# Order of VectorE's work after a gate chunk in five feed-forward blocks: the convolution and token sums ahead of the weight split instead of behind it

## What was changed

On VectorE, after a gate chunk, the convolution (first block only) and the token sums (at the chunks in T_SUMS) now come directly after the evacuation, ahead of `weight_sums` and `ffn_lo` of chunk p + 2. Before, they came behind them. No instruction is added, taken away or resized, and the other engines' programs are as they were.

```diff
                     elif kind == "gate":
                         evacuated(i, p, gate_b[:, :, 1:1 + S])
+                        if i == 0:
+                            dve.wait_ge(f_ready, past(f))
+                            convolved(it)
+                        for j in T_SUMS[i].get(p, []):
+                            token_sums(i, j)
                     elif it < STEPS - 1:
...
                     if kind_at(i, p + 2) == ("up", True):
                         weight_sums(i, p + 2)
                     ffn_lo(i, p + 2)
-                    if kind == "gate" and i == 0:
-                        dve.wait_ge(f_ready, past(f))
-                        convolved(it)
-                    for j in T_SUMS[i].get(p, []):
-                        token_sums(i, j)
                     if p == T_ROUND[i]:
                         token_lo(i, 0)
                         token_lo(i, 1)
```

## What the kernel has to compute

```python
def conv_ffn(n, w_up, conv_w, conv_b, w_down):          # the first of the five
    u, g = jnp.split(n @ w_up, 2, axis=-1)
    gp = jnp.pad(g, ((0, 0), (pad, pad), (0, 0)))
    gc = sum(gp[:, j:j + S] * conv_w[j] for j in range(CONV_WIDTH)) + conv_b
    return (jax.nn.silu(gc) * u) @ w_down

def swiglu(x, w_gate, w_up, w_down):                     # the other four
    return (jax.nn.silu(x @ w_gate) * (x @ w_up)) @ w_down
```

## Where the time went without the edit

| what | before |
|---|---|
| median of 3 runs | 2739.28 us (2738.6 to 2739.3) |
| profiled execution: time, span | 2739.3 us, 2737.5 us |
| TensorE matmul busy | 2708.9 us, 99% of the span |
| VectorE busy | 2098.3 us, 77% |
| ScalarE busy | 1007.1 us, 37% |
| GpSimd busy | 588.7 us, 22% |
| chain that ended last | TensorE 94%, VectorE 3% |
| TensorE's waits for `w_lo` (VectorE), whole span | 8.4 us, 4 times, longest 4.1 us |
| of these in the second feed-forward block, 960 to 1060 us | 6.8 us, 3 times |

### Profiler output for the unedited kernel

How to read it: one execution, slowest core, us unless ns; L and a number is a source line. 1 busy time by engine, 2 the same in 40 slices (tenths; PEclk the granted TensorE clock), 3 DMA queues, 4 the chain that set the end, 5 groups by cost and what they waited for, 6 DMA issues and landing times.

```text
span 2737.5 us, 38306 instructions
## 1 busy us (share of the span) xinstructions
PE 2708.9 (99%) x15572; PEld 2376.3 (87%) x15572; DVE 2098.3 (77%) x2061; ACT 1007.1 (37%) x1083; POOL 588.7 (22%) x314
## 2 busy tenths in 40 slices
PE   9999999999999999999999999999999999999999
PEld 7978889878888888999768899998999988889998
DVE  5778766558777789897575898878988765698884
ACT  4333524334232343333354433334333322243332
POOL 0124014041000382111322311114111142511110
PEclk9999999999999999999999999999999999999999
DMA  4212133222222322323311222232322332222232
GB/s 168 84 71 68 43 108 127 104 77 90 100 104 93 116 85 93 108 93 116 108 47 62 92 97 104 94 122 93 108 104 97 108 108 94 107 81 105 108 106 95
DMA packets 39758, 266.18 MB, mean 97 GB/s; under 512 B 4528, under 2 KB 5808, under 8 KB 8240
## 3 DMA queue, kind: packets, MB, share of 16 engines
q1 hardware_dynamic: 38016, 259.02, 26.7%
q10 hardware_dynamic: 1584, 4.87, 0.5%
HBM read 261.77 MB, written 2.10 MB: 96 GB/s over the span
## 4 chain that ended last, share of the span: by engine, by line
PE 94%; DVE 3%; ACT 1%; POOL 1%; issue 1%; DMA 0%; SPq 0%; POOLq 0%; DVEq 0%; ACTq 0%
PE ps L2023 29%; PE ps L2024 29%; PE ps L2025 29%; PE ps L2253 1%; DVE w_lo L1024 1%; PE ps L2319 1%; PE ps L2350 1%; PE ps L2641 1%; PE ps L2613 1%; PE ps L2275 1%; DVE t_lo L1100 0%; PE ps L2333 0%; ACT w_hi L525 0%; POOL sq L1872 0%; PE ps L2625 0%
## 5 line engine op out<-in xcount | busy, mean ns | idle before, releaser
L525 ACT ACTIVATE w_hi<-stage 128x2048 fp32r<-128x2048 f32 (+1 forms) x241 | 419.9, 1742 | 614.9 <-PE ps L2025 612.3
L2023 PE MATMUL ps<-x_hi,w_hi 128*128 128x512 f32 (+1 forms) x1792 | 643.5, 359 | 2.0 <-DVE w_lo L1203 1.8
L2024 PE MATMUL ps<-x_lo,w_hi 128*128 128x512 f32 (+1 forms) x1792 | 633.6, 354 | 0.0
L2025 PE MATMUL ps<-x_hi,w_lo 128*128 128x512 f32 (+1 forms) x1792 | 633.6, 354 | 0.0
L1024 DVE TENSOR_TENSOR w_lo<-stage,w_hi 128x2048 fp32r<-128x2048 f32 (+1 forms) x241 | 567.6, 2355 | 42.5 <-ACT w_hi L525 42.5
L1901 POOL TENSOR_TENSOR up_b<-up_b,gate_b 128x1024 f32<-128x1024 f32 x50 | 176.3, 3527 | 1201.9 <-DVE up_b L1083 826.9
L2023 PEld LDWEIGHTS ps<-x_hi,w_hi 128*128 128x128 f32 x1792 | 339.4, 189 | 50.7 <-issue 3.6
L2024 PEld LDWEIGHTS ps<-x_lo,w_hi 128*128 128x128 f32 x1792 | 339.5, 189 | 47.4 <-issue 3.6
L2025 PEld LDWEIGHTS ps<-x_hi,w_lo 128*128 128x128 f32 x1792 | 339.2, 189 | 46.8
L2023 PE MATMUL ps<-f_hi,w_hi 128*128 128x512 f32 x880 | 343.2, 390 | 2.4 <-DVE w_lo L1024 2.4
L2024 PE MATMUL ps<-f_lo,w_hi 128*128 128x512 f32 x880 | 343.0, 390 | 0.0
(11 more groups left out here) (443 smaller groups left out, 4731.8 us busy)
## 6 DMA issues: line engine op xcount, KB each, us to landing
stage<-in_stream SPq DMA_DIRECT2D x242, 1024.0 KB, 4.9
h<-in_x ACTq DMA_DIRECT2D x2, 1024.0 KB, 5.3
out_x<-h SPq DMA_DIRECT2D x8, 256.0 KB, 2.3
h<-in_x SPq DMA_DIRECT2D x6, 256.0 KB, 3.6
mem_raw<-in_mem ACTq DMA_DIRECT2D x1, 1024.0 KB, 4.9
stage<-in_stream SPq DMA_DIRECT2D x6, 128.0 KB, 3.8
h<-in_x SPq DMA_DIRECT2D x1, 512.0 KB, 5.4
mask_f<-in_constants ACTq DMA_DIRECT2D x1, 448.0 KB, 6.2
```

The lines of the kernel that those rows point to most:

```text
L525: act.activation(w_hi[slot][:, 0:width], stage[slot][:, 0:width], ACT.Copy).then_inc(hi_ready, 1)
L2023: pe.matmul(out_ap, wh, xh, start=first, stop=False)
L2024: pe.matmul(out_ap, wh, xl, start=False, stop=False)
L2025: return pe.matmul(out_ap, wl, xh, start=False, stop=last)
```

## Timing with the edit

Run time went up by 0.97%.

The changed kernel takes 2765.51 us (median of 4 runs, 2764.47 to 2766.23) against 2739.06 us before: a ratio of 1.0097, 95% interval 1.0079 to 1.0114, or 26.5 us slower.

A forecast was written before the change was run, and what follows sets the result against it. The prediction took TensorE, busy 99% of the span, as the bound. It summed 4.6 (first block), 0.3 (gate 1), 10.5 (blocks three to five) and 1.7 (second block) to 17 us, so 2756.4 us, range 2751 to 2761.

The forecast's parts named there:

- the place and the size of the wait at the third chunk: Chunk 2 of each block: the split ends after TensorE wants it, a wait of 4.6 us in the first, 4.2 in others.
- the later gates of the first block: First block, later gates: only 4 us of convolution precede the split, which still ends just inside the next chunk; cost nothing.
- how much later waits take up: Later waits return 0.7 us per block in blocks three to five, leaving 3.5 each; in the second block 1.7 is left.
- the second gate chunk of the first block: Gate 1 of the first block: costs perhaps 0.3 us more.
- the step that priced a wait at its own length: TensorE's chunks: any wait put in front is paid unless a later wait takes it up; a chunk takes about 11.0 us.
- The prediction's own rival: Chunk 2: split still in time, earlier token sums remove 3.0 us of waits, 2736 us; chances 0.01 faster, 0.03 within 0.2%.

## Afterwards

### Why the prediction gave the direction and the place, and 17 us instead of 26

**The main cause.** TensorE is the bound, and it waits 3.85 to 4.60 us for the weight split of the third chunk (chunk 2) in each of the five feed-forward blocks. The split is the subtraction on VectorE that makes w_lo, and the token sums, in the first block the convolution too, now stand ahead of it. Waits for weight splits and token remainders went from 11.4 to 25.8 us. That is 14.4 us more, where the profiled span grew by 24.3. The rest is TensorE's clock: behind each of the five waits it is granted at 0.50 (1.2 GHz in place of 2.4) for 2 us or more, and behind the kernel's start the same 15524 matmuls take 10.4 us more. (The start itself was 0.5 us shorter in this execution.) With 16 matmuls whose result nothing reads put into each of the five waits, on top of the change, the kernel took 2754.75 us against 2765.51 us for the change alone: the order of VectorE was the same, the work 18 us more, and 10.8 us came back.

**Right: the place and the size of the wait at the third chunk.** The prediction set the end of the split (631.9 us in the first block, 7.6 us later than before) against the time at which TensorE is through with the chunk ahead (627.3 us) and gave waits of 4.6 us in the first block and 4.2 in the others. The trace has 4.60, 3.85, 3.88, 3.88 and 3.87 us. That 4.6 came out exactly is in part luck: the split begins 7.3 us later, not 7.6, and TensorE is through 0.2 us earlier than placed, at 631.71 - 4.60 = 627.1. In the other blocks TensorE is through 0.3 to 0.4 us later than placed. With the convolution alone ahead of the split only 1.05 us of wait was new, and the kernel took 2739.77 us against 2738.84 before (ratio 1.0004, 0.9995 to 1.0014).

**Right: the later gates of the first block.** At its gate chunks from the third on only the 4 us convolution stands ahead of the split, and the prediction let it cost nothing. From one round of three chunks to the next, VectorE's addition of a down chunk into h comes at the same distance before and after. Before, in its timeline:

```profile
713.99 2.29 DVE L1159 SCALAR_TENSOR_TENSOR h<-ps,h 128x2048 f32<-128x2048 f32 x1 [0.88 <-PE ps L2025]
...
745.85 2.29 DVE L1159 SCALAR_TENSOR_TENSOR h<-ps,h 128x2048 f32<-128x2048 f32 x1 [0.87 <-PE ps L2025]
```

and after:

```profile
720.54 2.29 DVE L1159 SCALAR_TENSOR_TENSOR h<-ps,h 128x2048 f32<-128x2048 f32 x1 [0.68 <-PE ps L2025]
...
752.39 2.29 DVE L1159 SCALAR_TENSOR_TENSOR h<-ps,h 128x2048 f32<-128x2048 f32 x1 [0.67 <-PE ps L2025]
```

31.86 and 31.85 us for one round.

**Slightly off: how much later waits take up.** For blocks three to five the prediction gave 3.5 us each after taking off 0.7 us of old waits; the trace has 3.9 - 0.7 = 3.2. For the second block, where TensorE had waited for VectorE before the change too, it left 1.7 us; the waits there were 7.6 us before and 7.4 after, so no waiting was left. For the second gate chunk of the first block, which also has convolution and sums ahead of the split, it gave 0.3; 0.53 was measured. In all 17.1 us were forecast for the waiting and 14.4 came.

**Wrong: the step that priced a wait at its own length.** The prediction added up pauses and let the matmuls behind them run at the rate that they had before (about 11 us for a chunk). In the last block 11 matmuls ran in the 5 us behind the pause at granted clock 0.50; with the pause filled, 23 ran in 5 us at 1.00. No term of the sum stood for that. Behind the kernel's start it is 10.4 us of matmul time. Ahead of the five blocks' first new waits TensorE's timeline stands -0.5, 6.6, 7.7, 13.6 and 18.4 us behind that of before, and 24.3 at the end of the span; so the blocks cost 7.1, 1.2, 5.8, 4.8 and 5.9 us, where the forecast had 4.9, 1.7 and 3.5 for each of the last three. That the second block came near its 1.7 us is luck, as none of it is more waiting. The 14.4 us of waiting alone would have given 2753.5 us, inside the stated range; the slower matmuls carried the time past its upper end of 2761 us. The medians lie 26.5 us apart and the profiled spans 24.3; the other 2.2 us have no trace. The trace of before could have told: its one wait of 4.13 us, at 1045 us in the second block, has the same mark behind it (start us, duration us, instruction, wait; then stretches of TensorE before the change: length, busy us (matmuls), granted clock, DMA share, GB/s):

```profile
1041.00:1046.00 5.00, 0.87 (x7) 0.99 0.00 0
1046.00:1050.00 4.00, 4.00 (x23) 0.58 0.73 262
```

23 matmuls of half the width took 4 us at clock 0.58. The section on HAM oscillation (HAM is that page's name for the block that gates the clock) in the page "TensorE: Matmul & The Clock Gate" of the Trainium skill describes this pattern, a wait of TensorE after which the next tile starts at the lower clock; this case agrees for the wait of 4.13 us, with the clock at 0.58 over the 4 us behind it. The prediction has no word on the clock, and in the page before, where it stands as a mean over 40 slices of the span, all slices are at 0.9 or above, so such dips don't show there.

**The rivals.** That the slow matmuls came from the weight transfer at that moment is refuted by the kernel with the filled waits: clock 1.00 beside the same transfer (239 GB/s; 231 behind the unfilled wait). That the convolution costs at every gate chunk is refuted by the kernel with only the convolution moved: 2739.77 us against 2738.84. The prediction's own rival, a split still in time and 3.0 us of waits for token remainders removed by the earlier token sums, fails at its first half: TensorE reached chunk 2 no later than placed in the first block, and waited 3.85 us or more in every block. The waits for the remainders are gone, but the earlier sums aren't the reason. The subtraction that makes the first remainders begins 18.5 us after the first matmul of chunk 1, before (2415.98 - 2397.45) and after (2434.34 - 2415.82):

```profile
2415.98 4.16 DVE L1100 TENSOR_TENSOR t_lo<-t_f,t_hi 128x1024 fp32r<-128x1024 f32 x2
```

```profile
2415.82 0.79 PE L2023 MATMUL ps<-x_hi,w_hi 128*128 128x512 f32 x1
2434.34 4.16 DVE L1100 TENSOR_TENSOR t_lo<-t_f,t_hi 128x1024 fp32r<-128x1024 f32 x2
```

VectorE does the same work between the two evacuations in another order, so only the split comes later; the remainders are in time because TensorE, held up at chunk 2, now wants them later.

### What to carry to other kernels

When an engine's order is changed, set the end of what is now second against the time at which the bounding engine wants it, chunk by chunk: here the same convolution was free at ten gates, cost a 1 us wait at the eleventh, and convolution and token sums together, 7.3 us ahead of the same split, cost a wait of 4.6 us. If the waiting engine is TensorE, price a pause of about 4 us as more than its length (of four pauses of 2.1 us in one run, three cost more than that, too): here 14.4 us of waits brought 10.4 us of slower matmuls with them. Look at the granted clock in stretches of a few microseconds behind the waits that the trace already has, not at its average over the span.

### What the runs showed of the hardware that was not expected

- A pause of TensorE of 3.85 to 4.6 us was followed by the clock at 0.50 in each of the five blocks; with the pauses filled by matmuls on operands already in place, so that 0.22 to 0.98 us of them was left, the clock stayed at 1.00 behind all five, and the kernel gained 10.8 us for 18.2 us more of matmul work.
- The same wait doesn't always cost the same. With three of the four token sums ahead of the split, the clock was 0.66, 0.70 and 0.66 over about 5 us at pauses of 2.08 to 2.10 us in three blocks and 1.00 in a fourth. In the second block a wait of 2.37 us was followed by a clock of 1.00 over 4 us in the kernel before, and the same wait, of 2.35 us, by 0.57 with only the convolution moved. A wait of 1.84 us there was followed by 0.50 (1031 to 1033 us) in the changed kernel, and one of 1.83 us by 1.00 with three of the four sums ahead. No run here shows what decides it.
